# Loading the first token block once and norming it on chip; the gates' branch order

## The edit

The first window's `xpT` is loaded as sixteen f32 chunks of 128 x 1024 (`xf`) through SyncE's queue; its load with conversion and its token-major load (`xt0`) are gone. ScalarE squares each chunk and VectorE sums the squares (`wacc`); the odd chunks are cast to bf16 by ScalarE, the even ones by VectorE. A matmul with ones (`ws`) after the first projection gives the sums by token. The first ten pieces come ahead of that projection, and the "rs" pieces ahead of the second. In the gates, branch 0 is now the short convolution's. The first three w_o blocks wait for less, and the first one waits for the last merged block only at its last step.

```diff
-    pre[1] += [("rs", 0, 0), ("rs", 0, 1)]
...
+PRE[2][1:1] = [("rs", 0, 0)]
+PRE[2][3:3] = [("rs", 0, 1)]
+PIECES = PRE[0] + PRE[1] + PRE[2] + [p for u in PLAN for s in u for p in s]
...
-        xt0 = [at("xt0_%d" % i, [128, D], F32, R_D + 8192 * i) for i in range(4)]
+        xf = [at("xf%d" % i, [128, 1024], F32, R_D + (4096 * i if i < 8 else O_XT + 4096 * (i - 8))) for i in range(10)]
+        wsq = [at("wsq%d" % i, [128, 1024], F32, R_E + 3 * SLAB + 4096 * i) for i in range(2)]
+        wacc = at("wacc", [128, 1024], F32, R_D + O_RS)
...
                 for k in range(KC):
-                    if w < NWIN and c == 0 and k % 4 == 0:
+                    if i == 0:
+                        if k % 2 == 0:
+                            pe.wait_ge(even_cast, k // 2 + 1)
+                        else:
+                            pe.wait_ge(odd_cast, k // 2 + 1)
+                    elif 1 <= w < NWIN and c == 0 and k % 4 == 0:
                         m = 4 * w + k // 4
-                        pe.wait_ge(xT_in[m % 6], 16 * (m // 6 + 1))
+                        pe.wait_ge(xT_in[m % 6], 16 * xT_use(m))
...
-            for s in range(3):
-                for p in PRE[s]:
-                    piece(p)
-                if s < 2:
-                    lx_project(s)
+            for p in PRE[0] + PRE[1]:
+                piece(p)
+            lx_project(0)
+            pe.wait_ge(cv_done, 2)
+            pe.wait_ge(wacc_done, KC - 1)
+            stats(wacc, 4, 8)
+            for p in PRE[2][0:4]:
+                piece(p)
+            lx_project(1)
+            piece(PRE[2][4])
...
+                    project(0, slab_view(("in", 20 + j), 16), hT, KC, col=2, w0=(1 - br) * 128)
                     wait_slab(("oc", j // 2))
                     if n == 0:
-                        pe.wait_ge(ylg_done, 8)
+                        pe.wait_ge(z_done, 24)
                     elif br == 1:
                         pe.wait_ge(tm_done, j + 1)
                         if j == 0:
-                            pe.wait_ge(z_done, 24)
+                            pe.wait_ge(ylg_done, 8)
                     else:
                         pe.wait_ge(pm_done, j)
-                    project(3, slab_view(("oc", j // 2), 8), (ylgT, zT)[br], 8, w0=((j % 2) * 2 + br) * 128)
+                    project(3, slab_view(("oc", j // 2), 8), (zT, ylgT)[br], 8, w0=((j % 2) * 2 + 1 - br) * 128)
...
-            pe.wait_ge(merged_done, 16)
+            pe.wait_ge(merged_done, 15)
...
+                    elif n < 3:
+                        pe.wait_ge(sig_done, 32)
                     else:
-                        pe.wait_ge(sig_done, 32)
                         pe.wait_ge(pm_done, 16)
                     wv, w0 = wo_view(m)
                     for k in range(KC):
+                        if n == 0 and k == KC - 1:
+                            pe.wait_ge(merged_done, 16)
...
+            def chunk_squares(k):
+                b, use = xf_of(k)
+                act.wait_ge(xf_in[b], 16 * use)
+                if k == 0:
+                    act.wait_ge(result, RESULT_NO[("st0",)])
+                elif k == 1:
+                    act.wait_ge(result, RESULT_NO[("bc0",)])
+                elif k >= 3:
+                    act.wait_ge(wacc_done, k - 2)
+                dst = wacc if k == 0 else wsq[k % 2]
+                act.activation(out=dst[:, :], in_=xf[b][:, :], func=AF.Square).then_inc(wsq_done, 1)
+                if k % 2 == 1:
+                    act.activation(out=xT[:, k, :], in_=xf[b][:, :], func=AF.Copy).then_inc(odd_cast, 1)
+            def first_rms():
+                act.wait_ge(result, RESULT_NO[("ws",)])
+                act.activation(out=sm[:, 88:96], in_=ps[:, 4, 0:8], func=AF.Sqrt, scale=1.0 / D,
+                               bias=sm[:, 72:73]).then_inc(wrms_done, 1)
...
+            chunk_squares(0)
+            chunk_squares(1)
             scale_weights(0)
             scale_weights(1)
+            chunk_squares(2)
             for n in range(3):
                 read_piece(SC[n], n)
+            chunk_squares(3)
             sc_acc(0)
-            tile_squares(0)
-            for p in PRE[0][4:7]:
+            for k in range(4, 10):
+                chunk_squares(k)
+            for n, p in enumerate(PRE[0][4:7]):
                 read_piece(p)
-            for t in range(1, 8):
-                tile_squares(t)
-            window_rms(0)
+                chunk_squares(10 + n)
+            for k in range(13, KC):
+                chunk_squares(k)
             sc_acc(1)
+            first_rms()
             scale_weights(2)
+            scale_weights(3)
             xc_start(0)
-            scale_weights(3)
             tile_squares(8)
             tile_squares(9)
...
-            act.wait_ge(ylg_done, 8)
+            act.wait_ge(u_done, NU)
...
+            def chunk_sum(k):
+                if k >= 1:
+                    dve.wait_ge(wsq_done, k + 1)
+                    if k >= 2:
+                        dve.wait_ge(wacc_done, k - 1)
+                    dve.tensor_tensor(out=wacc[:, :], in0=wacc[:, :], in1=wsq[k % 2][:, :], op=ALU.add).then_inc(wacc_done, 1)
+                if k % 2 == 0:
+                    b, use = xf_of(k)
+                    dve.wait_ge(xf_in[b], 16 * use)
+                    dve.tensor_copy(out=xT[:, k, :], in_=xf[b][:, :]).then_inc(even_cast, 1)
+            chunk_sum(0)
             for n in range(3, NSTART):
                 read_piece(SC[n], n)
-            for p in PRE[0] + PRE[1][0:3]:
+            chunk_sum(1)
+            read_piece(PRE[0][0])
+            chunk_sum(2)
+            for n in range(3):
+                read_piece(PRE[0][1 + n])
+                chunk_sum(3 + n)
+            for k in range(6, 11):
+                chunk_sum(k)
+            for n, p in enumerate(PRE[1]):
+                chunk_sum(11 + n)
                 read_piece(p)
+            for k in range(14, KC):
+                chunk_sum(k)
+            sc_taps(1)
             window_diag(0, 0)
-            for p in PRE[1][3:5]:
+            for p in PRE[2][0:4]:
                 read_piece(p)
             lx_scale(0)
             conv(0)
-            for p in PRE[2]:
-                read_piece(p)
+            read_piece(PRE[2][4])
...
-            for m in range(4):
-                load_xT(m)
...
+            def load_chunk(k):
+                b, use = xf_of(k)
+                if use == 2:
+                    sp.wait_ge(wsq_done, k - 7)
+                    if k % 2 == 0:
+                        sp.wait_ge(even_cast, (k - 8) // 2 + 1)
+                    else:
+                        sp.wait_ge(odd_cast, (k - 8) // 2 + 1)
+                    sp.wait_ge(xf_in[b], 16)
+                elif k >= 2:
+                    sp.wait_ge(h_done, b + 1)
+                sp.dma_start(out=xf[b][:, :], in_=xpT_d[0, :, k, :]).then_inc(xf_in[b], 16)
...
+            load_chunk(0)
+            load_chunk(1)
             load_weights(0)
             load_weights(1)
-            for n in range(8):
-                load_tile(n)
+            for k in range(2, 10):
+                load_chunk(k)
             load_weights(2)
             load_weights(3)
+            for k in range(10, KC):
+                load_chunk(k)
             load_tile(8)
-            load_weights(4)
-            load_tile(9)
-            load_weights(5)
-            load_tile(10)
-            load_weights(6)
-            load_tile(11)
-            load_weights(7)
-            for n in range(12, 24):
+            for h in range(4, 8):
+                load_weights(h)
+                load_tile(5 + h)
+            for n in range(13, 24):
```

More of the change, by code:

```diff
@@ L77 @@
 PRE, PLAN = piece_plan()
-PIECES = [p for ps_ in PRE for p in ps_] + [p for u in PLAN for s in u for p in s]
+PRE[2][1:1] = [("rs", 0, 0)]
+PRE[2][3:3] = [("rs", 0, 1)]
+PIECES = PRE[0] + PRE[1] + PRE[2] + [p for u in PLAN for s in u for p in s]
 PIECE_NO = {p: n for n, p in enumerate(PIECES)}
@@ L135, in result_order @@
         order += [piece(p) for p in PRE[s]]
-        if s < 2:
-            order.append((("lx", s), ()))
+        if s == 1:
+            order += [(("lx", 0), ()), (("ws",), ())]
+        if s == 2:
+            order.insert(-1, (("lx", 1), ()))
     for i in range(NU):
@@ L295, in build_program @@
         wst_in = [sem("wst_in%d" % i) for i in range(2)]
-        xt0_in = [sem("xt0_in%d" % i) for i in range(4)]
+        xf_in = [sem("xf_in%d" % i) for i in range(10)]
         xt_in = sem("xt_in")
@@ L306, in build_program @@
         w_scaled = sem("w_scaled")
+        wsq_done, odd_cast = sem("wsq_done"), sem("odd_cast")
         ssq, ss2, wrms_done = sem("ssq"), sem("ss2"), sem("wrms_done")
@@ L317, in build_program @@
         const_done = sem("const_done")
+        wacc_done, even_cast = sem("wacc_done"), sem("even_cast")
         macc_done, mrs_done, mdg_done, h_done = sem("macc_done"), sem("mrs_done"), sem("mdg_done"), sem("h_done")
@@ L347, in slab_view, with xf_of, xT_use @@
```

(56 more changed lines are left out.)

## What the kernel has to compute

```python
h = rmsnorm(x, g_mix)
p = h @ w_in                  # lru_x, lru_gate, sc_b, sc_c, sc_v (1024 each), gate_lru, gate_sc (2048 each)
xc = causal_dwconv(lru_x, lru_conv_w) + lru_conv_b
y_lru = rg_lru(xc, ...)       # a linear recurrence over all tokens before
y_lru = (gelu(lru_gate) * y_lru) @ lru_w_out
y_sc = (sc_b * causal_dwconv(sc_c * sc_v, sc_conv_w)) @ sc_w_out
merged = sigmoid(gate_lru) * y_lru + sigmoid(gate_sc) * y_sc
x = x + merged @ w_o
h = rmsnorm(x, g_ffn)
u = causal_dwconv(h @ ffn_w_up, ffn_conv_w)
x = x + (silu(u[:, :5632]) * u[:, 5632:]) @ ffn_w_down
return rmsnorm(x, g_final)
```

## The kernel as it stood

| | |
|---|---|
| median of 3 runs | 2032.48 us (2031.37 to 2034.25) |
| profiled execution | 2038.54 us, slowest core's span 2037.0 us |
| TensorE busy | 1906.2 us (94% of the span) |
| VectorE busy | 1060.2 us (52%) |
| ScalarE busy | 758.6 us (37%) |
| DMA, mean over the span | 97 GB/s (0 to 60 us: 239 GB/s; 100 to 150 us: 219 GB/s) |
| chain that ended last | TensorE 76%, VectorE 11%, ScalarE 5%, DMA 4% |

### One profiled run, no edit

One profiled execution on the slowest core, in us unless ns is written; L12 is line 12 of the kernel. 1 busy time (PEld: TensorE's weight loads), 2 busy tenths in 40 slices (PEclk: granted clock), 3 DMA queues, 4 the chain that ended last, 5 costly groups with the idle time before them and its releaser, 6 DMA issues.

```text
span 2037.0 us, 30455 instructions; the slowest of 8 cores (2025.0 to 2037.0 us)
## 1 busy us (share of the span) xinstructions
PE 1906.2 (94%) x11658; PEld 1157.6 (57%) x11732; DVE 1060.2 (52%) x1206; ACT 758.6 (37%) x871; POOL 113.7 (6%) x196
## 2 busy tenths in 40 slices
PE   1769999898998999999999999999999999999997
PEld 0434545454555666666666656565565655656666
DVE  4437788888773111111356454545635456355547
ACT  4258877766884001111122322231221322313233
POOL 0000000000000000000000000000000000000035
PEclk9977899999998999999999999999999999999998
DMA  9975764324534334333646434343353432534404
GB/s 252 216 215 158 143 148 124 63 37 80 92 63 110 63 73 94 75 71 63 145 94 108 83 63 83 69 87 74 63 93 74 83 71 54 104 72 74 83 1 166
DMA packets 41710, 197.84 MB, mean 97 GB/s; under 512 B 3936, under 2 KB 18528, under 8 KB 20832
## 3 DMA queue, kind: packets, MB, share of 16 engines
q0 software_dynamic: 19008, 136.85, 37.4%
q1 hardware_dynamic: 22560, 59.05, 8.9%
HBM read 324.33 MB, written 8.39 MB: 163 GB/s over the span
## 4 chain that ended last, share of the span: by engine, by line
PE 76%; DVE 11%; ACT 5%; DMA 4%; issue 3%; SPq 1%; DVEq 0%; ACTq 0%; POOLq 0%; POOL 0%
PE ps L595 29%; PE ps L372 16%; PE ps L615 12%; PE ps L548 6%; PE ps L442 5%; PE ps L410 4%; DMA xt<-xw 3%; DVE xc L990 2%; PE ps L642 2%; DVE rr L1068 2%; DMA xm<-xmT 1%; DVE ii L1061 1%; DVE ab L970 1%; DVE ii L1057 1%; DVE sb_c L936 1%
## 5 line engine op out<-in xcount | busy, mean ns | idle before, releaser
L595 PE MATMUL ps<-h2T,slab 128*128 128x342 bf16 x4128 | 600.6, 307 | 0.0
L595 PEld LDWEIGHTS ps<-h2T,slab 128*128 128x128 bf16 x4128 | 399.9, 97 | 200.5 <-issue 2.9
L410 PE MATMUL ps<-hT,slab 128*128 128x342 bf16 (+1 forms) x1456 | 241.0, 323 | 21.8 <-DMA slab<-w_inp 7.1
L615 PE MATMUL ps<-gated,slab 128*128 128x512 bf16 x1125 | 247.2, 379 | 1.4
L372 PE MATMUL ps<-hT,slab 128*128 128x342 bf16 x1536 | 230.5, 308 | 0.0
L1186 DVE TENSOR_TENSOR xr<-ps,xr 128x1024 f32<-128x1024 f32 x144 | 172.2, 1220 | 98.1 <-PE ps L615 98.1
L1153 DVE SCALAR_TENSOR_TENSOR acv<-upv,par_s,acv 128x1024 f32<-128x1024 f32 x88 | 112.8, 1281 | 196.1 <-ACT acv L877 196.1
L410 PEld LDWEIGHTS ps<-hT,slab 128*128 128x128 bf16 x1456 | 147.5, 102 | 114.3 <-issue 31.6
L372 PEld LDWEIGHTS ps<-hT,slab 128*128 128x128 bf16 x1536 | 149.5, 97 | 75.8
L615 PEld LDWEIGHTS ps<-gated,slab 128*128 128x128 bf16 x1152 | 112.7, 98 | 134.7
L442 PE MATMUL ps<-xT,wlx 128*128 128x512 bf16 x749 | 179.7, 400 | 2.1 <-DMA xT<-xpT 0.5
(11 more groups left out here) (134 smaller groups left out, 1836.9 us busy)
## 6 DMA issues: line engine op xcount, KB each, us to landing
slab<-w_up POOLq DMA_DIRECT2D x44, 1024.0 KB, 8.1
slab<-w_inp POOLq DMA_DIRECT2D x36, 1024.0 KB, 9.6
xt<-xw SPq DMA_DIRECT2D x24, 1024.0 KB, 13.7
slab<-w_dn POOLq DMA_DIRECT2D x22, 1024.0 KB, 8.8
xT<-xpT POOLq DMA_DIRECT2D x12, 1024.0 KB, 18.9
xm<-xmT SPq DMA_DIRECT2D x16, 514.0 KB, 15.2
xs<-xmT SPq DMA_DIRECT2D x48, 171.0 KB, 3.4
wst<-w_lx SPq DMA_DIRECT2D x8, 1024.0 KB, 16.8
```

The lines of the kernel that those rows point to most:

```text
L410: last = pe.matmul(ps[:, bk, 0:c1 - c0], lhsT=wv[:, k, w0:w0 + 128], rhs=hT[:, k, c0:c1], start=(k == 0), stop=(k == KC - 1))
L595: last = pe.matmul(ps[:, 3 * wi + g, 0:GW], lhsT=wv[:, k, wi * 128:wi * 128 + 128], rhs=h2T[:, g, k, :], start=(k == 0), stop=(k == KC - 1))
L615: last = pe.matmul(ps[:, d0 + nb, :], lhsT=wd[cl // 2][:, cl % 2, m * 128:(m + 1) * 128], rhs=gated[H % 2][:, cl, nb * 512:(nb + 1) * 512] ...
```

## Timing with the edit

Run time went down by 1.2%.

| | before | after |
|---|---|---|
| median of 4 runs | 2033.37 us | 2010.62 us (2005.16 to 2010.91) |
| ratio to before, 95% interval | | 0.9883 (0.9869 to 0.9897) |
| profiled execution, span of its slowest core | 2038.54 us, 2037.0 us | 2010.57 us, 2009.0 us |
| mean span of the eight cores in it | 2030.4 us | 2003.6 us |
| HBM read | 324.33 MB | 315.94 MB |

The kernel became 1.17% faster. Shares are therefore also taken from cores 0 to 3 and from timed ratios.

A forecast was written before the change was run, and what follows sets the result against it. The prediction took the kernel's front to be held by data loads, with a chain of compute in the loop behind it. Savings of 17 + 4 + 2 = 23 us gave 2010 us, range 1996 to 2027.

The forecast's parts named there:

- The 35 us of DMA time: Front of the kernel: removing 8 MB of tile loads, at 239 GB/s, saves about 35 us of DMA time.
- The sums at 106 us: First window's statistics: the sums were expected to end near 106 us instead of 122.
- the 28 us expected for VectorE: Front, beside the first projections: fifteen sums and eight casts add about 28 us of work on VectorE.
- 24 were expected: Front, on ScalarE: sixteen half-size squares and eight casts take about 24 us instead of 16.
- the way to the other side: Front: VectorE's added 28 us overruns the saved loads; loop starts 12 us later, time about 2038 us; chance slower 0.08.
- 17 us at the loop's start: Start of the scan loop: 17 us counted as gained, since not all of the sums' earlier end arrives.
- Three more pieces ahead of the second projection: Front, TensorE: three more pieces stand before the second projection's start, losing part of the gain; no size given.
- The wait for a third slab: Front: one of the three added pieces needs a third slab, losing part of the gain; no size given.
- The tile through a single buffer: Loop's start: the first tanh waits for a tile through a single buffer, losing part of the gain; no size given.
- The row at 150.92 us: Profile row of the kernel before, taken by the prediction as the scan loop's first gate matmul, at 150.92 us.
- 4 + 2 us at the gates: Gates: the 4.0 us wait for the recurrent branch's output goes, and about 2 of 3.3 us for the last merged block.
- The sum: Whole kernel: 17 us at the loop's start plus 4 and 2 us at the gates make 23 us saved.

## Afterwards

### Why the prediction was right

**The main cause.** The front waited for DMA engines that carried the first token block twice. With the second load alone put back into the changed kernel, the time returned to 0.9990 of before (0.9979 to 1.0001), although the rest of the change, but for the casts, stayed; with the old order of work put back instead, it stayed at 0.9890. The change of the gates alone gave 0.9958, 8.5 us, which leaves 15.3 us of the whole 0.9883 to the front; 13.8 of them came with the single load in the old order of the pieces (0.9890 against 0.9958). Putting the load back costs more than that, because the new order suffers when the chunks come late.

In the trace of before, TensorE's longest gaps from 60 to 130 us were a wait for a slab of weights and one for the first block's statistics (start us, us, engine line op, idle before and its releaser):

```profile
104.81 8.85 PE L410 MATMUL ps<-hT,slab 128*128 128x343 bf16 x48 [7.07 <-DMA slab<-w_inp]
124.31 2.04 PE L399 MATMUL ps<-wdg,onesf 128*128 128x512 f32 x2 [10.65 <-DVE wdg L928]
```

Both are gone after the change. In the same trace, 60 to 130 us, the two DMA queues share the engines (queue: packets, MB, share of the 16 engines); the block's second copy is on q0, in four loads issued at 41.5 to 43 us that took 19.8 to 42.7 us to land, and weights are on both:

```profile
q1 hardware_dynamic: 1598, 11.65, 49.2%
q0 software_dynamic: 960, 5.37, 46.2%
```

Together they take 95% of the engines, so what one queue moves delays the other. The Trainium skill says (DMA: Bandwidth & Descriptors, section "Issuing engines are not separate DMA queues") that loads started from different engines run on the same 16 DMA engines and interleave. This case's trace agrees: with the block loaded again on GpSimd's queue, a chunk on SyncE's queue took 32.0 us from issue to landing in place of 7.6.

**The 35 us of DMA time.** The prediction took 8 MB at 239 GB/s. That was mis-sized: the traffic figure counts a converting load by the bf16 bytes written (5.37 MB above are 10.74 MB of f32 read). Over the whole kernel, HBM reads fell by 8.39 MB with the change while GpSimd's queue fell by 4.20 and SyncE's by nothing. By bytes read, the stretch moves 11.65 + 10.74 = 22.4 MB in 70 us, 320 GB/s, so 8.39 MB are about 26 us, an estimate. Putting the load back moved the loop's start by 23 us, which is nearer to 26 than to 35, though part of it is the stalls of the new order. No term of the forecast's sum was worked out from the 35 us.

**The sums at 106 us.** The forecast had them 16 us earlier, at 106 in place of 122. VectorE's last addition ended at 108.8 us; before, the last tile's square ended at 122.1 us, so 13.3 us were gained. The added work came out below the 28 us expected for VectorE: fifteen sums of 1.22 us and eight casts of 0.69 us are 23.8 us. On ScalarE sixteen squares of 1.05 us and eight casts of 1.04 us are 25.1 us, where 24 were expected. They hid beside TensorE's pieces, as forecast; the way to the other side, an overrun of VectorE, did not come.

**17 us at the loop's start.** The traces show 17.5 us on the mean of the cores and 15.6 on cores 0 to 3, which were at a granted clock of 0.93 to 0.97 from 150 to 200 us before; the timed ratios leave 15.3 us for the front. The size was right within 2 us, but the working does not carry it: the sums were to come 16 us earlier, not all of that was to arrive, and 17 is more than 16. Three reasons were given for losing part, none with a price. "Three more pieces ahead of the second projection" points the wrong way (and there are two, twelve for ten; three more stand ahead of the first): with the pieces back in the old order the loop's first tanh was 14.0 us earlier than before in place of 17.5. The wait for a third slab did not come: TensorE waits 2.04 us for VectorE and 3.19 us for ScalarE, which read the pieces out, and for no slab, where it had waited 7.07 us for one before. The tile through a single buffer is there. ScalarE had waited for it before as well; TensorE and ScalarE before, then TensorE after:

```profile
146.34 1.91 ACT L679 ACTIVATE xt<-xt 128x2048 f32<-128x2048 f32 x1 [7.67 <-DMA xt<-xw]
147.65 0.44 PE L449 MATMUL ps<-xcb,gwa_s 128*128 128x512 bf16 x1
```

```profile
129.37 0.59 PE L473 MATMUL ps<-xcb,gwa_s 128*128 128x512 bf16 x2
```

Before, the tile's square ended at 148.3 us, hardly later than the first gate's matmuls, and the wait was hidden. After, those matmuls are done at 130.0 us and the tanh begins at 136.12, behind the tile (a wait of 7.14 us), its square and a table load: on the profiled core some 6 us lie there still. The row at 150.92 us that the prediction took for the loop's first gate matmul is the second gate's; the first one's is the row at 147.65. Nothing in the sum rests on it.

**4 + 2 us at the gates.** Mis-sized: 8.4 us in the traces, and 8.5 us with the gates' part alone (0.9958 of before). The 4.0 us wait and 2.5 us of the 3.3 us wait went, as forecast. What the sum left out is the cost behind the wait: the granted clock was 0.72 from 636 to 642 us before, and the 24 matmuls after the idle time took 5.34 us; without the wait they run at 1.00 and take 3.69 us, 1.65 us less. 3.97 + 1.65 + 2.52 = 8.1 us.

**The sum.** 23 us were forecast; 22.75 were measured by the medians and 23.8 by the ratio. The closeness owes something to luck: the front gave about 2 us less by the timed ratios and the gates 2.5 us more, the first of these within the uncertainty of about 4 us. The mechanism, a front held by DMA engines that carry a block twice, is what the runs show.

### What to carry to other kernels

When several loads end one wait and the DMA engines are full, look for data that is loaded twice: here one f32 load, squared and cast on engines that were half idle, gave back about 15 us for about 30 us of added work off the path. A changed order of the pieces was worth little by itself here (about 3.5 us at the loop's start once the data came early), and it went with 22.8 us of gaps on TensorE when the second load was put back, as ScalarE read out results in one program order with work that waited for loads. An idle gap of TensorE can cost more than its length: here 3.97 us, and 1.65 us in the slower matmuls behind it. And a wait that is hidden before a change can end up on the path after it, as the 7 us for a tile did.

### What the runs showed of the hardware

A converting load (f32 in HBM to bf16) takes the DMA engines by what it reads: in the stretch above, the converting queue held the 16 engines 46.2% of 70 us for 5.37 MB written, 10.74 MB read, and the plain queue 49.2% for 11.65 MB; that is 48 and 47 engine-microseconds per MB read. So dropping either copy of the block should save about the same DMA time; this was worked out from one trace and not run.

In the trace of before, the granted clock of cores 4 to 7 stood at 0.79 to 0.81 in the window 150 to 200 us, and of cores 6 and 7 at 0.81 also from 200 to 250 us, between the two levels of 1.2 and 2.4 GHz (0.5 and 1.0 of full). The matmuls of core 6 agree: 16 of 128x512 took 4.20 us there, and 32 took 6.91 us in the kernel after, 262 ns for 216 ns each, 0.82. It is not a mixture of the two levels: all 91 records of this shape from 155 to 200 us on core 6 last 435 to 438 ns, and 379 on core 0. The idle time ahead, up to 121 to 124 us, does not tell the cores apart: it was 9.31 us on core 5, which was then at 0.81, and 10.45 us on core 1, which was at 0.97. Why the clock stood between the levels on those four cores only is open.
